# Choice of keys, samples' scores and time steps in one block; the input's norm in the first projection block; sixteen gate tiles in the samples' attention

### Which function is being tuned?

```python
def mixer_projection(x, p):
    return split_cols(rms_norm(x, p['norm1_g']) @ p['w_in'])

def indexer_topk(iq, iw, ik, q_pos, n_sel):
    s = jnp.einsum('bthd,bsd->bths', iq, ik, preferred_element_type=F32) * IDX_DIM ** -0.5
    score = jnp.einsum('bth,bths->bts', iw.astype(F32), jax.nn.relu(s))
    k_pos = jnp.arange(ik.shape[1])
    score = jnp.where(k_pos[None, None, :] <= q_pos[None, :, None], score, -jnp.inf)
    _, idx = lax.top_k(score, n_sel)
    return idx
...
    dt = jax.nn.softplus((dt_raw + p['dt_bias']).astype(F32)).reshape(B, T, SSD_GROUPS, SSD_HEADS_PER_GROUP)
    A = -jnp.exp(p['a_log'].astype(F32)).reshape(SSD_GROUPS, SSD_HEADS_PER_GROUP)
...
        acum = jnp.cumsum(dtc * A, axis=1)
...
        decay = jnp.exp(acum[:, -1:] - acum) * dtc
...
def ssd_recurrent(xs, dt, A, bm, cm, h0):
    def step(h, inp):
        xt, dtt, bt, ct = inp
        h = h * jnp.exp(dtt * A)[..., None, None] + jnp.einsum('bgr,bgrp,bgn->bgrpn', dtt, xt, bt)
        y = jnp.einsum('bgn,bgrpn->bgrp', ct, h)
        return h, y
...
    merged = (jax.nn.sigmoid(g_a) * (y_ssd @ p['w_branch_a'])
              + jax.nn.sigmoid(g_b) * (y_att @ p['w_branch_b']))
    x = x + merged @ p['w_out']
    h = rms_norm(x, p['norm2_g'])
```

### What was edited?

- The norm of x moves from `norm_in` into `project_attention`. x is loaded, squared and summed in four parts, and each step of the first tile waits only for its own eighth of the normed x.
- `choose_prompt`, `score_sample` and `time_steps` become one block, `choose`, with 7 tiles: the last three run between the choice's end, the samples' scores and the sums of the time steps. The widening of the time steps over channels is one matrix product with a small constant instead of 16 with a loaded table (`d_spread` goes). The scratch lies in the room of the gates, which are not yet written.
- z and x/B/C tiles are dealt in a new order. `prepare_attention` has 7 tiles, `attend_prompt` 34, of which the last two stand in its closing steps.
- All 16 gate tiles are in `attend_sample`: four behind visits 3, 6, 9 and 12 of the keys, two behind the keys, ten between the values.
- The waits for three stores and the loads of the samples' bias tables move to other blocks.

```diff
-Z0 = N_ATT + 1
-XBC0 = Z0 + N_Z
-GATE0 = XBC0 + N_XBC
-N_LAST = 10
+FIRST0 = N_ATT + 1
+GATE0 = FIRST0 + N_Z + N_XBC
+N_LAST, N_KEYS = 16, 4
...
+COLUMNS = "z" * 7 + "x" * 4 + "z" * 3 + "x" * 28 + "z" * 6
+Z_AT, X_AT = ({FIRST0 + n: COLUMNS[:n].count(kind) for n in range(len(COLUMNS)) if COLUMNS[n] == kind}
+              for kind in "zx")
...
+    def multiply(self, pe, n, ready=None):
...
+            if ready is not None:
+                ready(c)
...
+            for i in range(PARTS):
+                sp.dma_start(k.xT[:, i * WIDE:(i + 1) * WIDE, :], k.d_xT[:, i * WIDE:(i + 1) * WIDE, :]
+                             ).then_inc(x_loaded[i], 16)
...
+                pj.multiply(pe, n, (lambda c: pe.wait_ge(done, c + 1)) if n == 0 else None)
...
+            for i in range(PARTS):
+                act.wait_ge(x_loaded[i], 16)
+                act.activation(xsq[:, i * WIDE:(i + 1) * WIDE, :], k.xT[:, i * WIDE:(i + 1) * WIDE, :], ACT.Square
+                               ).then_inc(squared, 1)
...
+        @block.vector
+        def _(dve):
...
+            for c in range(KD):
+                dve.scalar_tensor_tensor(out=k.xn[:, c, :], in0=k.xT[:, c, :], scalar=g1[:, c:c + 1],
+                                         in1=rms[:], op0=ALU.mult, op1=ALU.mult).then_inc(done, 1)
...
+            sp.dma_start(k.o_ik[:], k.misc[0:HD, :]).then_inc(k.pa_stored, 16)
+            sp.dma_start(k.o_v[:], k.att[:, V0:V0 + 2, :]).then_inc(k.pa_stored, 16)
+            sp.dma_start(k.ts["bias"], k.d_dtb[:]).then_inc(k.steps_loaded, 16)
+            sp.dma_start(k.ts["alog"], k.d_alog[:]).then_inc(k.steps_loaded, 16)
+            sp.dma_start(k.dskip[:], k.d_dskip[:]).then_inc(k.steps_loaded, 16)
...
-            sp.dma_start(k.o_k[:], k.att[:, K0:K0 + 2, :]).then_inc(stored, 16)
...
-            sp.wait_ge(stored, 48)
...
-def choose_prompt(nc, k, tiles):
-
-    TAIL = 4
+def choose(nc, k, tiles):
+
+
+    TAIL, STEPS = 3, SEL_P // 8
...
+        beside = shares(tail, STEPS)
...
+            k.proj.multiply(pe, tail[0])
+
+            pe.wait_ge(rectified, len(steps))
+            for h in range(IH):
+                pe.matmul(small[:, h * TS:(h + 1) * TS], k.selhi if h % 2 else k.sello,
+                          k.att[:, IQ0 + h // 2, TP:T], start=True, stop=True)
+            pe.matmul(small[0:TS * IH, 128:128 + TS], k.iwsel, k.misc[:, TP:T], start=True, stop=True
+                      ).then_inc(spread, 1)
+            k.proj.multiply(pe, tail[1])
...
+                if b == 1:
+                    pe.wait_ge(diag, TS)
+                if b:
+                    scores(b - 1)
+                if b == 5:
+
+                    pe.wait_ge(s_weighed, 2)
+                    pe.wait_ge(dA_ready, 1)
+                    pe.matmul(cum[:, 0:NP_], k.tri, k.dA[:, 0:NP_], start=True, stop=True)
+                    pe.matmul(cum[:, NP_:2 * NP_], k.ones, k.dA[:, 0:NP_], start=True, stop=True
+                              ).then_inc(cumulated, 1)
+
+            k.proj.multiply(pe, tail[2])
+            pe.wait_ge(s_rectified, 1)
+            for at, n in ((0, 512), (512, 512), (1024, 1)):
+                mm = pe.matmul(ps[0:TS, at // 512, 0:n], wsel[:], sr[:, at:at + n], start=True, stop=True)
+            mm.then_inc(summed, 1)
+            pe.wait_ge(each_ready, 1)
+            pe.matmul(px, k.half_of, k.ts["each"][rows, :], start=True, stop=True,
+                      tile_position=(DT_P, 0)).then_inc(widened, 1)
...
+            act.wait_ge(abs_ready, 1)
+            act.activation(e, a, ACT.Exp, scale=-1.0).then_inc(e_ready, 1)
+            act.wait_ge(k.steps_loaded, 48)
+            act.activation(alog, alog, ACT.Exp).then_inc(alog_ready, 1)
+            k.proj.evacuate(act, tail[0])
+            act.wait_ge(u_ready, 1)
+            act.activation(l, u, ACT.Ln).then_inc(log_ready, 1)
...
+            k.proj.evacuate(act, tail[1])
+            for b in range(TS):
...
+                if b == 4:
+                    act.wait_ge(dA_ready, 1)
+                    act.activation(both[rows, TS:2 * TS], k.dA[rows, NP_:ALL], ACT.Exp).then_inc(both_dA, 1)
...
+            act.wait_ge(seg_ready, 1)
+            act.activation(seg, seg, ACT.Exp).then_inc(dec_exp, 1)
+            act.activation(k.etot[:], cum[:, NP_:2 * NP_], ACT.Exp).then_inc(etot_ready, 1)
+            k.proj.evacuate(act, tail[2])
+            act.wait_ge(etot_ready, 1)
...
+            dve.memset(iqd[:], 0.0).then_inc(cleared, 1)
+            dve.memset(x, 0.0).then_inc(cleared, 1)
+            dve.wait_ge(cleared, 2)
...
+            dve.wait_ge(k.steps_loaded, 48)
+            dve.tensor_tensor(x[:, 0:NP_].rearrange("p (c h) -> p c h", c=2), k.mnat[:, :, DT_P:P],
...
+            dve.scalar_tensor_tensor(out=a, in0=x, scalar=-1.0, in1=x, op0=ALU.mult, op1=ALU.max
+                                     ).then_inc(abs_ready, 1)
...
+                for tile in beside[step]:
+                    k.proj.convolve(dve, tile)
+                if step == 1:
+                    dve.wait_ge(e_ready, 1)
+                    dve.tensor_scalar(u, e, 1.0, None, ALU.add).then_inc(u_ready, 1)
+                    dve.wait_ge(u_ready, 1)
...
+                if step == 4:
+                    dve.wait_ge(spread, 1)
+                    for b in range(TS):
+                        dve.tensor_copy(iqd[:, b, b * IH:(b + 1) * IH],
+                                        small[:, 0:IH * TS].rearrange("p (h b) -> p h b", b=TS)[:, :, b]
+                                        ).then_inc(diag, 1)
...
+            dve.wait_ge(log_ready, 1)
+            dve.wait_ge(ratio, 1)
+            dve.tensor_tensor(l, l, e, ALU.subtract).then_inc(log_out, 1)
...
+            dve.tensor_tensor(each[rows], both[rows, :].unsqueeze(1).broadcast_to([SSDH, KI, 2 * TS]),
+                              k.tile_of.unsqueeze(2).broadcast_to([SSDH, KI, 2 * TS]), ALU.mult).then_inc(each_ready, 1)
...
+            dve.wait_ge(summed, 1)
+            for at, n in ((0, 512), (512, 512), (1024, 1)):
+                o = dve.tensor_copy(k.negs[:, at:at + n], ps[0:TS, at // 512, 0:n])
+            o.then_inc(read, 1)
+            dve.wait_ge(widened, 1)
+            dve.tensor_copy(k.ex[:], px.rearrange("p (c n) -> p c n", c=KI)).then_inc(last, 1)
...
-        share = shares(tiles, N) + [[]] * LAG_O
-        assert SEL_S // 8 == N
+        share = shares(tiles[:-2], N) + [[], tiles[-2:-1], tiles[-1:]]
+        assert LAG_O == 3 and SEL_S // 8 == N
...
+            sp.dma_start(k.as_hot, k.d_hots[:]).then_inc(k.bias_loaded, 16)
+            sp.dma_start(k.as_rel, k.d_relbh[:]).then_inc(k.bias_loaded, 16)
...
-        after = [[]] * VK + [[0, 1]] + shares(range(2, N_LAST), TS)
+        after = ([[(t - 3) // 3] if t % 3 == 0 and 3 <= t < 3 + 3 * N_KEYS else [] for t in range(VK)]
+                 + [[N_KEYS, N_KEYS + 1]] + shares(range(N_KEYS + 2, N_LAST), TS))
         turn = [t for t, gs in enumerate(after) for _ in gs]
-        weights_at = [VK + NG + 1 if t == VK else VK + NG + 2 * (t - VK) for t in turn]
+        weights_at = [t + NG + 1 if t <= VK else VK + NG + 2 * (t - VK) for t in turn]
...
-            sp.dma_start(hot, k.d_hots[:]).then_inc(c_loaded, 16)
-            sp.dma_start(rel[:], k.d_relbh[:]).then_inc(c_loaded, 16)
...
-                if VK - gates.SLOTS <= visit < VK:
-                    gates.load(sp, visit - VK + gates.SLOTS)
+                if visit - NG < gates.SLOTS:
+                    gates.load(sp, visit - NG)
...
+                if n % 2 == 1 and n // 2 < VK:
+                    for g in after[n // 2]:
+                        gates.multiply(pe, g)
...
+                if n % 2 == 0 and n:
+                    for g in after[n // 2 - 1]:
+                        gates.evacuate(act, g)
...
-        ends = [Z0, Z0 + 6, Z0 + 14, END - BANKS, END]
+        ends = [FIRST0, FIRST0 + 7, FIRST0 + 14, END]
         part = [list(range(a, b)) for a, b in zip(ends, ends[1:])]
-        norm_in(nc, k)
         project_attention(nc, k)
         with ExitStack() as inner:
             k.hankel, k.negp = tensors(nc, inner, hankel=(P, HEADS, TP), negp=(P, 2, TP))
             prepare_attention(nc, k, part[0])
-            choose_prompt(nc, k, part[1])
-            score_sample(nc, k)
+            choose(nc, k, part[1])
             attend_prompt(nc, k, part[2])
-        time_steps(nc, k, part[3])
...
-    spread = np.zeros((P, D_INNER), np.float32)
-    spread[DT_P:] = np.arange(SSDH)[:, None] == np.arange(D_INNER)[None] // HD
...
+    h = np.arange(SSDH)[:, None]
+    x[DT_P:, 256:272] = h // 2 == np.arange(KI)[None]
+    x[DT_P:, 128:256] = h % 2 == i[None] // HD
```

More of the change, by code:

```diff
@@ L93, in signals @@
     return sem
[L96 to L141, removed]
 class Projection:
@@ L305, in project_attention @@
         table, = (sem("table"),)
+        xsq, g1, rms = tensors(nc, ctx, n1_xsq=(P, KD, T), n1_g=(P, KD), n1_rms=(P, T))
+        sums = ctx.enter_context(nc.psum_tensor("n1_ps", [P, 512], F32))
```

(137 more changed lines are left out.)

247 lines of the change are left out of this document (52 added, 195 removed).

### Where does the old version spend its time?

One profiled execution on the slowest core, in us unless ns is written; L12 is line 12 of the kernel. 1 busy time (PEld: TensorE's weight loads), 2 busy tenths in 40 slices (PEclk: granted clock), 3 DMA queues, 4 the chain that ended last, 5 costly groups with the idle time before them and its releaser, 6 DMA issues. The chain is left out here.

```text
span 1479.5 us, 17316 instructions
## 1 busy us (share of the span) xinstructions
PE 1257.2 (85%) x4988; PEld 770.5 (52%) x4988; DVE 857.2 (58%) x2345; ACT 580.8 (39%) x1542; POOL 383.9 (26%) x510
## 2 busy tenths in 40 slices
PE   5997899999677878889989999877778777777776
PEld 4876578777555557758867555322223222222221
DVE  1044369998284334551116867878965667776444
ACT  1153237878383404320004444343343333333343
POOL 1320012222021110010002445443534334333341
PEclk8998999999796889899999999999999999999999
DMA  4563123334289462123337999999999999999995
GB/s 151 172 214 99 58 93 122 111 103 148 100 285 327 149 232 76 29 72 117 112 127 297 420 421 421 421 420 421 421 422 421 421 421 420 421 421 419 421 413 238
DMA packets 80185, 391.26 MB, mean 264 GB/s; under 512 B 13432, under 2 KB 23192, under 8 KB 43744
## 3 DMA queue, kind: packets, MB, share of 16 engines
q0 software_dynamic: 43104, 287.92, 47.5%
q1 hardware_dynamic: 36016, 100.68, 19.9%
q10 hardware_dynamic: 976, 1.61, 0.3%
HBM read 378.43 MB, written 11.60 MB: 264 GB/s over the span
## 5 line engine op out<-in xcount | busy, mean ns | idle before, releaser
L2039 DVE CUSTOM_DVE_ANT_0 pe_uv<-pe_uv,pe_hnat 128x1024 f32<-128x1024 f32 x264 | 322.9, 1223 | 195.4 <-DMA pe_uv<-d_uv,pe_idx 180.5
L1899 POOL DMA_INDIRECT pe_uv<-d_uv,pe_idx x256 | 268.0, 1047 | 398.4 <-PE pe_acc L1776 184.3
L1776 PE MATMUL pe_ph<-pe_uv,pe_dg 128*128 128x512 f32 x512 | 253.0, 618 | 69.8 <-ACT pe_dg L1843 69.8
L1776 PE MATMUL pe_acc<-pe_uv,pe_dg 128*128 128x512 f32 (+1 forms) x544 | 257.8, 610 | 49.3 <-ACT pe_dg L1843 49.3
L181 PE MATMUL pi_ps<-xn,pi_w 128*128 128x264 f32 x944 | 228.3, 399 | 9.5 <-PEq L87 9.5
L1776 PEld LDWEIGHTS pe_ph<-pe_uv,pe_dg 128*128 128x128 f32 x512 | 87.0, 189 | 235.3 <-ACT pe_dg L1843 173.1
L181 PEld LDWEIGHTS pi_ps<-xn,pi_w 128*128 128x128 f32 x944 | 183.5, 198 | 42.8 <-issue 11.3
L1837 ACT ACTIVATE pe_gl<-pe_a 128x1 f32<-128x1 f32 x264 | 53.4, 202 | 379.0 <-DVE pe_a L2039 378.5
L1776 PEld LDWEIGHTS pe_acc<-pe_uv,pe_dg 128*128 128x128 f32 (+1 forms) x544 | 93.7, 184 | 205.0 <-ACT pe_dg L1843 118.2
L1843 ACT ACTIVATE pe_dg<-cst,pe_w 128x128 f32<-128x128 f32 x256 | 102.7, 401 | 8.3
L1840 ACT ACTIVATE pe_w<-pe_gl,pe_gw 128x1 f32<-128x1 f32 x256 | 75.4, 295 | 8.3
(11 more groups left out here) (296 smaller groups left out, 1655.9 us busy)
## 6 DMA issues: line engine op xcount, KB each, us to landing
pi_w<-d_w_in SPq DMA_DIRECT2D x71, 512.0 KB, 3.5
mw_w<-d_w_ab SPq DMA_DIRECT2D x24, 512.0 KB, 3.7
ss_h<-d_state SPq DMA_DIRECT2D x8, 1024.0 KB, 6.9
o_ssm_s<-ss_h SPq DMA_DIRECT2D x8, 1024.0 KB, 7.0
pq_w<-d_wq SPq DMA_DIRECT2D x16, 512.0 KB, 7.7
paged<-d_ck POOLq DMA_DIRECT2D x40, 128.0 KB, 3.3
lg_w<-d_w_in SPq DMA_DIRECT2D x10, 512.0 KB, 6.4
paged<-d_cv POOLq DMA_DIRECT2D x32, 128.0 KB, 4.9
```

The lines of the kernel that those rows point to most:

```text
L1776: mm = pe.matmul(accs[n][0:m, 4 * half:4 * half + 4, :], lhsT, uv[:, r, D_MODEL + half * 512:D_MODEL + (half + 1) * 512], start=False, sto ...
L1899: pool.indirect_dma_start(uv[:, r, :], None, k.d_uv[:], bass.IndirectOffsetOnAxis(ap=src, axis=0)).then_inc(gathered[r], 16)
L2039: dve.tensor_tensor_reduce(uv[:, r, 0:D_MODEL], uv[:, r, 0:D_MODEL], hnat[:, n, :], 1.0, 0.0, ALU.mult, ALU.add, a[:, r:r + 1]).then_inc(d ...
```

### How long did it take before?

| | before |
|---|---|
| time, median of 3 (range) | 1476.19 us (1475.57 to 1476.94) |
| the profiled execution: time, span | 1481.15 us, 1479.5 us |
| TensorE busy, VectorE, ScalarE | 1257.2 us (85%), 857.2 us (58%), 580.8 us (39%) |
| TensorE busy from 400 to 500 us | 72.16 us of 100, granted clock 0.78 |
| chain that ended last | DMA 27%, PE 14% of the span |

### Faster or slower?

Change in run time: -2.7%.

The kernel took 1437.79 us (median of 4, 1433.94 to 1440.44) against 1476.57 us before (median of 4): a ratio of 0.9726, 95% interval 0.9687 to 0.9765, faster by 38.8 us. The profiled execution of after took 1440.44 us with a span of 1438.8 us, 40.7 us less than the span before. TensorE was busy 1243.5 us (86%), VectorE 857.1 (60%), ScalarE 580.9 (40%).

A forecast was written before the change was run, and what follows sets the result against it. Up to the end of the samples' attention TensorE was taken to set the pace, at 3.73 us a projection tile. Terms of -5 + 2 + 0 - 17 - 21 + 11 gave -30 us, so 1446 us, range 1432 to 1462.

The forecast's parts named there:

- the old block of time steps: Between the prompt's and samples' attention: the block held TensorE from 379.36 to 401.83 us; one block end stays, -21 us.
- The prompt's attention: Loses four projection tiles, 15 us at 3.73 us each, and its last two tiles fill the drain: -17 us.
- filling the drain: At the end of the prompt's attention: its last two tiles fill the drain, counted within that block's -17 us.
- The first block: Tiles start on the first product and the load comes in quarters, against 8.03 us of idle before: about -5 us.
- The choice and the samples' scores: One block loses a tile and a block end, but VectorE's selection carries more and ScalarE switches functions more: 0 us.
- The samples' attention: Takes six tiles more, 22 us; about half falls into idle pieces, the rest delays VectorE's state-update chain: +11 us.
- idle pieces: TensorE idle in the samples' attention, 1.01 us per visit and 3.71 us near the end, taking about half of 22 us.
- 3.71 us for pages near the end: Idle piece of TensorE in the samples' attention, waiting for pages, expected to take in part of the six added tiles.
- What follows only shifts: Everything behind the samples' attention only moves in time; no term for it in the sum.

### Why was the prediction right, and where it was not?

The forecast was 1446 us, 30 us less, and the time was 1437.79. The direction and most of the size came from the terms in front of the samples' attention; a gain that the forecast did not have, 10.5 us in the last stage, made up for terms that fell short.

- **Main cause: the old block of time steps is gone from TensorE's path.** From the last product of the prompt's attention to the samples' first product it was 23.91 us before and is 1.74 after: 22.2 us, forecast 21. TensorE's own rows of before name the parts: two tiles at 9.03 us, a wait of 2.61 for VectorE's chain, 6.3 for the sums and the widening (5.75 of it the 16 products), 4.49 for a block end and a load, and 1.44 for another block end.

```profile
375.87 2.05 PE L742 MATMUL ap_pso<-ap_pt,vnat 128*128 128x128 f32 x8 [3.10 <-ACT ap_pt L805]
...
391.00 0.43 PE L911 MATMUL ts_ps<-dA,cst 128*128 128x64 f32 x2 [2.61 <-DVE dA L871]
...
391.59 5.75 PE L916 MATMUL ts_px<-ts_both,ts_spread 32*128 32x16 f32 x32
```

Two experiments price parts of it. The chain alone, put back as a block without tiles or loads, costs 8.2 us there and returns 4.2 us in the block of the choice. Before's kernel with the one-product widening is 5.5 us shorter from the prompt's first product to the samples'. With the two tiles that makes 22.7 us, near the 22.2 measured, but the wait for the load was not taken apart. The two tiles are moved and not saved. So the fair measure is the whole from the prompt's first product to the end of the samples' attention, with 50 projection tiles in both kernels: 362.0 us before, 334.4 after, 27.6 less.

- **The prompt's attention: -12.6 us in place of -17, a mis-sized term.** The forecast took four tiles at 3.73 us from it, as if TensorE set the pace. In the trace before, from 230 to 274.3 us, TensorE was busy all 44.30 us, but VectorE 42.47 of them (96%), so there was little to win before VectorE took over (columns: window and its length, PE, PEld, DVE, ACT, POOL busy, granted clock, DMA share, GB/s):

```profile
230.00:274.30 44.30, 44.30 (x214) 35.72 (x212) 42.47 (x103) 37.51 (x79) 8.89 (x27) 1.00 0.35 116
```

In the kernel after VectorE does, in the later steps of the first half: 5.22 us per step where TensorE needs 4.73. With most of VectorE's search for the samples' keys left out of 16 steps, the step fell to 4.73 us and the stretch by 5.3. With six tiles put back the stretch grew by 16.6 us, 2.8 a tile. That run has as many tiles beside the steps as the kernel before, and two more in the closing steps, for which its stretch is 4.0 us longer than before's: filling the drain gave what was forecast or more, and the price of a tile beside the steps is the size that was wrong.

- **The first block: +0.1 us in place of -5, the step that failed.** The forecast saw the tiles start on the first product, which they do (4.37 us of idle in place of 8.03), but not that the constants would land later. x in four transfers went out ahead of them and ScalarE's six small loads now go out at the same time, and the last constant, 4 KB, took 8.0 us from issue to landing in place of 5.5. So the first sums began at 11.79 us in place of 8.03 (11.0 to 11.9 us in the five kernels that share this block, with the first tile at 20.95 to 22.96; the old block had it at 22.86 and, in the kernel before with after's inputs, at 21.22). With the constants loaded behind the first quarter and ScalarE's loads issued later they began at 5.88 us, and the first tile at 16.96. The two moves were made together; which of them weighs more was not tried. The Trainium skill, "DMA: Bandwidth & Descriptors", in the section "Issuing engines are not separate DMA queues", says that transfers started by different engines run on the same 16 DMA engines and interleave; this trace agrees as far as it goes, as the 384 KB load on ScalarE's queue took 7.5 us to land here and 3.6 us in the kernel before, which issued it at 23.74 us.
- **The choice and the samples' scores: -1.9 us, forecast 0.** The term held within what two profiles can tell. With the time steps taken out into a block of their own the choice took 55.90 us in place of 60.13: the time steps cost 4.2 us there.
- **The samples' attention: +7.2 us, forecast +11: the sign held, the mechanism is not borne out.** The forecast let about half of the six tiles' 22 us fall into idle pieces. One of the pieces that it named, 3.71 us for pages near the end, stood at 468.85 us, 67 us into the 146.52. With six gate tiles put back into the prompt's attention, so that ten are left here as before, the stretch took 134.34 us, where before it had taken 146.52 (columns as above; before, this run with ten gates, and the kernel after):

```profile
401.83:548.35 146.52, 112.60 (x873) 81.82 (x874) 68.30 (x404) 64.03 (x179) 30.05 (x56) 0.85 0.71 251
```

```profile
380.33:514.67 134.34, 105.74 (x873) 77.66 (x874) 70.81 (x421) 64.07 (x179) 30.13 (x56) 0.91 0.78 275
```

```profile
367.04:520.74 153.70, 127.64 (x970) 96.20 (x970) 70.99 (x422) 66.88 (x186) 30.04 (x56) 0.92 0.74 261
```

From ten gates to sixteen TensorE's busy time grows by 21.9 us and its idle time falls only from 28.6 to 26.1; it is 26.1 to 30.0 us in the five kernels with these sixteen gates. So in these executions next to nothing of the tiles fell into idle pieces, and the stretch without them had become shorter by 12.2 us, 6.9 of it TensorE's busy time for the same 873 products, at a mean granted clock of 0.91 in place of 0.85. By these profiles it is luck that +7.2 came near +11. But the execution with ten gates was the fastest of five, 8.4 us under their median: if all of that lay in this stretch, the six tiles would have cost 11.0 us, as forecast. So the cost of the tiles is known as 11 to 19 us, and why the rest became shorter is open.

The stretch also varies by itself: with the same 16 gates it took 153.7 to 159.2 us in five kernels. With the shorter search and with the early constants it began about 6 us earlier and took 4.1 and 5.4 us longer, so neither gain showed in the time. But with before's inputs it began only 1.1 us earlier and took 5.5 us longer, so it is not shown that the earlier start made it longer. Putting six gate tiles back gave 1442.16 us, with an interval that overlaps that of the kernel after: the move of the six tiles, worth 11 us by the forecast's terms (22 saved, 11 paid), is not shown to have gained anything.

- **"What follows only shifts" was wrong.** The last stage, whose instructions did not change, fell from 712.84 to 702.36 us: 10.5 of the 40.7 us between the profiles. This comes with the list of inputs. The change drops a 1 MB table and widens a small constant by 16 columns. With before's inputs under the new kernel the last stage took 712.6 us at 421 GB/s; with the new inputs under before's kernel 703.6 us at 427. That it is the place of the gathered rows in memory is only argued: no address was moved by itself. A rival is left beside it: the small constant is allocated on the chip ahead of the gather's target, so its 16 more columns (64 bytes a partition) probably move that target too, and they went with the list in every run. Chunks and merge fell by 2.6 us; the six runs with after's inputs spread over 215.0 to 216.7 us there, and this is left open.

Between the two profiles, the stretches in front of the samples' attention gave 34.8 us where the forecast summed 41, the samples' attention took 3.8 us less than forecast, and 13.1 us that the forecast did not have came from behind it. So the time fell within the range partly because misses offset each other.

### What carries over to other kernels?

Take the pace of a stretch from the engine that will set it after the change: here VectorE was at 96% beside a TensorE at 100%, and work taken off TensorE came back at less than its own length (2.8 us for a tile of 3.73). Follow a gain to the end of the next block before counting it: two gains of 5 to 6 us ahead of the samples' attention did not show in the time, though that stretch also varies by 5.5 us between kernels. When tiles move from one block to another, compare stretches that hold the same tiles in both kernels. And when a change alters the list of inputs, compare the stages it does not touch as well, or exchange the inputs alone: here a quarter of the gain came with them.

### What did the runs show of the hardware?

- The rate of the same gather went with the set of inputs: 421 GB/s with before's list, in two kernels, and 427 GB/s with after's, in six. The last stage of some 700 us is 10 us longer with the first. The DMA share is 1.01 in both. Whether the place of the rows in memory or that of their target on the chip does it, no run tells. The Trainium skill, "HBM Reference", in "Specifications (TRN2)", gives about 425 GB/s for a core that streams alone, bounded by its 16 DMA engines; both rates lie within 1% of it.
- Loads beside a kernel's first constants matter: the same constants had landed at 8.0 us in the two kernels with the old first block, at 11.0 to 11.9 us in five with the new one, and at 5.9 us in one execution with the constants ahead. What differed was the order, the splitting and the timing of some 1.5 MB of other loads.
